# Prompt attention of a hybrid decoder layer: from one head a step to both kv heads a step

## The chip, the cores and the metric

The kernel runs on one core of one Trainium2 chip. The metric is the device time of one execution in microseconds, taken as the median of the runs.

## What is computed

One step of a one-layer hybrid decoder: 1024 prompt tokens and 8 decode tokens go through RMSNorm, one input projection, two parallel head groups (sparse attention with three branches, and a gated linear recurrence), an output projection, a SwiGLU feed-forward and a gated embedding. All of it is fp32. The change lies in the attention of the prompt tokens alone. There are 8 query heads of 64 columns; 4 of them share each of the 2 kv heads (k), and g numbers the 4 within a kv head. For 1024 prompt tokens the top 16 of 16 selected blocks are all blocks, so the selected branch is plain causal attention:

```python
def masked_softmax(s, mask):
    s = jnp.where(mask, s.astype(jnp.float32), NEG_INF)
    return jax.nn.softmax(s, axis=-1) * mask
...
o_cmp, p_cmp = compressed_attention(q_a, kv_blocks, qpos)      # 63 compressed blocks
o_slc = selected_attention(q_a, kvs_all, top_idx, sel_ok, qpos)  # causal over up to 1024 keys
o_win = window_attention(q_a, kv_ext, win_kpos, qpos, win_prefix.shape[1])  # last 512 keys
o_nsa = (gate_a[:, :, 0] * o_cmp + gate_a[:, :, 1] * o_slc + gate_a[:, :, 2] * o_win)
```

## The kernel before

The prompt has 8 tiles of 128 tokens (QT = 8). `prompt_attention` is called twice, as part 0 and part 1, with the scores of the decode tokens between them (`decode_scores`). Each part takes two of the four g: a hardware loop of two turns (`Fori(0, TURNS)`, register j) whose body is written out for 32 items. An item of `prompt_items` is one kv head k, one query tile i and one kind. A "slc" item holds the i + 1 key tiles of the causal branch; a "near" item holds the window branch (up to 5 key tiles, first tile masked by `window_add`, last by `causal_add`) and behind it one more tile of 128 columns for the compressed blocks. Kinds alternate, and near items take the query tiles from the last to the first, so that a short one meets a long one.

For one item: TensorE multiplies the queries by the keys into the PSUM half `m.pair[n % 2]` (L1257, L1260); VectorE adds the masks in PSUM (L1370), takes the maximum of each row (L1379, L1380) and makes the bias of the exponential (L1385); ScalarE takes the exponential with its row sum (L1324, L1327); GpSimd zeroes the barred compressed blocks of a near item (L1346); TensorE turns the probabilities tile by tile (L1272) into the two banks `turn_bank`; VectorE copies the first four turned tiles to SBUF and ScalarE the rest (L1307, L1314); TensorE multiplies them by the values (L1285, L1288); VectorE divides by the row sum, applies the gate and adds into `out_pair` (L1399 to L1416). Scores, probabilities and output banks each have two buffers, so two items are in flight, and TensorE's order is scores of n+1, product of n-1, turn of n.

Both kv heads of a query lie in one tile of 128 partitions, 64 each. So that a product sees one head alone, each turn of the loop copies the queries of a head into its half of a zeroed tile:

```python
nc.vector.tensor_copy(query[half, k], m.q_a[half, bass.ds(j + part * TURNS, 1), 0:SEQ] ...)   # L1423
```

The zeroing (L1356, once a part), this copy, the copy of the gates (L1425) and, at the end of a turn, the copy of `out_pair` to `o_nsa` (L1439) stand outside the 32 items. `prepare_attention` loads four masks (L1144) and ends when they have landed. While a part runs, SP fetches 112 pages of 64 KB for the decode tokens (L1173).

Of the kernel before, what the change touches and what calls it, by code (L numbers as in the profile page):

```python
# [42 lines left out]
BLOCK32 = 32  # L43

# [1088 lines left out]
def prepare_attention(nc, m):  # L1133

    with ExitStack() as stack:
        sem = phase(nc, stack)
        done = sem("gates_done")
        masks_in = sem("attention_masks_in")
        block = stack.enter_context(nc.Block())

        @block.sync
        def _(sp):
            for target, source in zip(m.masks, ("causal_add", "window_add", "cmp_add", "cmp_keep")):
# [8 lines left out]
def prompt_items():  # L1152

    items = []
    for k in range(KVH):
        for i in range(QT):  # L1160
            items.append((k, i, "slc", 0, i + 1))
            o = QT - 1 - i
            first = max(0, o - WINDOW // P)
            items.append((k, o, "near", first, o + 1 - first))
    return items
# [11 lines left out]
def prompt_attention(nc, m, part, cache):  # L1177
# [6 lines left out]
    with ExitStack() as stack:  # L1184
# [11 lines left out]
        items = prompt_items()  # L1196
        N = len(items)
        work = m.over_work()
        TURNS = GQA // 2
        query = over("query_pair", [P, KVH, SEQ])  # L1200
        probs = over("probs", [P, 2, SEQ])
        probs_t = over("probs_turned", [P, 2, QT, P])
        out = over("out_pair", [P, QT, KVH, HEAD])
        gate = sb("gate_pair", [P, QT, KVH, 3])
        top, bias, total = sb("score_max", [P, 2, 2]), sb("exp_bias", [P, 2, 2]), sb("exp_total", [P, 4, 2])
        coefficient = sb("branch_coefficient", [P, 4, 2])
        causal, beyond, cmp_add, cmp_keep = m.masks
        pages_in = sem("pages_in")
        cleared = sem("queries_cleared")
        staged = sem("pair_staged")  # L1210
# [12 lines left out]
        added = sem("window_branch_added")  # L1223
        combined = sem("branch_combined")
        written = sem("pair_written")
        block = stack.enter_context(nc.Block())

        def is_near(n):
            return items[n][2] == "near"

        def key_tiles(n):

            return items[n][4] + is_near(n)

        def nears(n):
            return sum(is_near(x) for x in range(n))

        NEARS = nears(N)

# [7 lines left out]
        def _(pe):  # L1247
            def scores(j, n):
                k, i, kind, first, tiles = items[n]
# [4 lines left out]
                keys = m.k_win if is_near(n) else m.k_slc  # L1254
# [4 lines left out]
                if is_near(n):  # L1259
                    last = nc.tensor.matmul(pair[:, tiles * P:(tiles + 1) * P], lhs, m.kc_prompt[:],  # L1260
                                            start=True, stop=True)
                last.then_inc(scores_done, 1)

            def turn(j, n):
                if is_near(n):
                    pe.wait_ge(probs_masked, j * NEARS + (nears(n) + 1))
                pe.wait_ge(probs_ready, j * N + (n + 1))
                if n >= 1:
                    pe.wait_ge(kept_act, j * N + n)
                    pe.wait_ge(kept_dve, j * N + n)  # L1270
                for t in range(key_tiles(n)):
                    last = nc.tensor.transpose(m.turn_bank[t // 4][:, (t % 4) * P:(t % 4) * P + P],  # L1272
                                               probs[:, n % 2, t * P:(t + 1) * P], m.identity[:])
                last.then_inc(turned, 1)

            def product(j, n):
                k, i, kind, first, tiles = items[n]
                pe.wait_ge(kept_act, j * N + (n + 1))
                pe.wait_ge(kept_dve, j * N + (n + 1))
                if n >= 2:  # L1280
                    pe.wait_ge(combined, j * N + (n - 1))
                o = m.bank[6 + n % 2]
                v, at = (m.kv_b, 128) if is_near(n) else (m.kv_a, 384)
                for t in range(tiles):
                    last = nc.tensor.matmul(o[:, 0:P], probs_t[:, n % 2, t], v[:, first + t, at:at + P],  # L1285
                                            start=t == 0, stop=t == tiles - 1)
                if is_near(n):
                    last = nc.tensor.matmul(o[:, P:2 * P], probs_t[:, n % 2, tiles], m.vc_prompt[:],  # L1288
                                            start=True, stop=True)
# [12 lines left out]

        def keep_turned(copy, n, b):

            t0, t1 = 4 * b, min(key_tiles(n), 4 * b + 4)
            if t0 < t1:
                return copy(probs_t[:, n % 2, t0:t1],  # L1307
                            m.turn_bank[b][:, 0:(t1 - t0) * P].rearrange("p (t q) -> p t q", q=P))
            return None

        @block.scalar
        def _(act):
# [3 lines left out]
            with act.Fori(0, TURNS) as j:  # L1316
                for n in range(N + 1):
                    if n < N:
                        act.wait_ge(bias_ready, j * N + (n + 1))
                        if n >= 2:  # L1320
                            act.wait_ge(turned, j * N + (n - 1))
                        w = items[n][4] * P
                        if is_near(n):
                            nc.scalar.activation(probs[:, n % 2, w:w + P], m.pair[n % 2][:, w:w + P], ACT.Exp,  # L1324
                                                 scale=SCALE, bias=bias[:, n % 2, 1:2],
                                                 accum_out=total[:, n % 4, 1:2])
                        nc.scalar.activation(probs[:, n % 2, 0:w], m.pair[n % 2][:, 0:w], ACT.Exp, scale=SCALE,  # L1327
                                             bias=bias[:, n % 2, 0:1],
                                             accum_out=total[:, n % 4, 0:1]).then_inc(probs_ready, 1)
                    if n >= 1:  # L1330
                        act.wait_ge(turned, j * N + n)
                        if n >= 3:
                            act.wait_ge(product_done, j * N + (n - 2))
                        last = keep_turned(copy, n - 1, 1)
                        if last is not None:
                            last.then_inc(kept_act, 1)
                        else:
                            act.sem_inc(kept_act, 1)  # L1338

        @block.gpsimd  # L1340
        def _(pool):
            def mask_blocks(j, n):

                w, i = items[n][4] * P, items[n][1]
                pool.wait_ge(probs_ready, j * N + (n + 1))
                nc.gpsimd.tensor_tensor(probs[:, n % 2, w:w + P], probs[:, n % 2, w:w + P],  # L1346
                                        cmp_keep[:, 56 - 8 * i:56 - 8 * i + P], ALU.mult).then_inc(probs_masked, 1)

            with pool.Fori(0, TURNS) as j:
                for n in range(N):  # L1350
                    if is_near(n):
                        mask_blocks(j, n)

        @block.vector
        def _(dve):
            nc.vector.memset(query[:], 0.0).then_inc(cleared, 1)  # L1356
            dve.wait_ge(cleared, 1)

            def mask_steps(n):
                return 1 if not is_near(n) else 3 if items[n][4] == 5 else 2  # L1360

            MASKS = sum(mask_steps(n) for n in range(N))

            def maximum(j, n):
                k, i, kind, first, tiles = items[n]
                dve.wait_ge(scores_done, j * N + (n + 1))
                pair, w = m.pair[n % 2], tiles * P

                def add(a, mask):
                    nc.vector.tensor_tensor(pair[:, a:a + P], pair[:, a:a + P], mask, ALU.add).then_inc(masked, 1)  # L1370

# [1075 lines left out]
```

## Time and profile before

| | us |
|---|---|
| median of 3 runs | 2458.67 (2458.37 to 2462.81) |
| profiled execution, its own time | 2462.74 |
| span of the profiled execution | 2460.9 |
| part 0 of the prompt attention | 845.70 to 1070.6 of the span |
| part 1 of the prompt attention | 1128.7 to 1352.7 of the span |
| share of the span busy: TensorE, VectorE, ScalarE, GpSimd | 86%, 43%, 25%, 2% |

PE is TensorE's matmul, PEld its weight load, DVE VectorE, ACT ScalarE, POOL GpSimd, SP SyncE. An fp32 matmul runs as two passes, and each has a MATMUL and a LDWEIGHTS record; a transpose is one pass. The records of passes overlap, so a group's busy time is the union, and the distance of two starts tells what a pass costs. PEclk is the clock that TensorE was granted, 1.00 for 2.4 GHz and 0.50 for 1.2 GHz, averaged over a stretch. Averages over the whole span say little here: the two parts are 18% of it, and the stages beside them have other limits.

### The profile page before, as it was taken

Reading aid. Unit: us, or ns where it says so; the run is one execution under the profiler, and the core shown is the slowest. Engines: PE = TensorE matmul, PEld = TensorE weight load, DVE = VectorE, ACT = ScalarE, POOL = GpSimd, SP = SyncE. Lnnn points to the kernel's source line nnn. Section 1 sums busy time; section 2 is a strip of 40 time slices with the busy share of each in tenths; the row PEclk is TensorE's granted clock in tenths of the full one; section 3 lists DMA queues with packets and bytes.
Section 4 is the critical chain, followed back from the end, with each engine's and each line's share of the span. In section 5 each row is a group of like instructions: output and inputs, shape, how many; then the busy total and the mean of one; then the engine's idle time right before and its main releaser. Section 6 shows DMA issues by size and latency. Waiting matters only on the chain. (4 is left out here: it accounts for less than half of the span.)

```text
span 2460.9 us, 37511 instructions
## 1 busy us (share of the span) xinstructions
PE 2115.6 (86%) x12893; PEld 1917.0 (78%) x12893; DVE 1046.6 (43%) x2465; ACT 608.5 (25%) x1333; POOL 47.3 (2%) x81
## 2 busy tenths in 40 slices
PE   4988989877999687856878479999999999999985
PEld 3976878666888566734766279999999998999885
DVE  6215733133000187847878235333233322334645
ACT  4213401201111133312323323332011210112442
POOL 2000000000000000000000000000000000000000
PEclk9988999887999799987989689999999999999998
DMA  3010021333222011011110131111111111111112
GB/s 108 33 34 1 1 94 43 112 123 86 77 68 68 18 49 50 11 62 31 51 40 0 53 129 43 43 51 43 43 44 50 43 43 36 55 41 39 49 43 80
DMA packets 97919, 128.43 MB, mean 52 GB/s; under 512 B 14145, under 2 KB 77786, under 8 KB 97002
## 3 DMA queue, kind: packets, MB, share of 16 engines
q1 hardware_dynamic: 89242, 118.98, 15.4%
q10 hardware_dynamic: 8592, 8.42, 1.0%
q8 instruction: 40, 0.66, 0.1%
q14 instruction: 45, 0.37, 0.0%
HBM read 118.12 MB, written 13.44 MB: 53 GB/s over the span
## 5 line engine op out<-in xcount | busy, mean ns | idle before, releaser
L312 PE MATMUL banks<-normed_high,dense_high 128*128 128x344 f32 x1248 | 401.8, 322 | 18.6 <-DVE ple_result L2140 11.2
L313 PE MATMUL banks<-normed_low,dense_high 128*128 128x344 f32 x1248 | 399.4, 320 | 0.0
L314 PE MATMUL banks<-normed_high,dense_low 128*128 128x344 f32 x1248 | 399.2, 320 | 0.0
L312 PE MATMUL banks<-xn_high,dense_high 128*128 128x344 f32 x720 | 234.4, 326 | 33.8 <-DVE dense_low L304 25.6
L312 PEld LDWEIGHTS banks<-normed_high,dense_high 128*128 128x128 f32 x1248 | 235.2, 188 | 21.6 <-DVE ple_result L2140 13.2
L313 PEld LDWEIGHTS banks<-normed_low,dense_high 128*128 128x128 f32 x1248 | 235.2, 188 | 0.3 <-issue 0.2
L314 PEld LDWEIGHTS banks<-normed_high,dense_low 128*128 128x128 f32 x1248 | 235.2, 188 | 0.0
L313 PE MATMUL banks<-xn_low,dense_high 128*128 128x344 f32 x720 | 232.8, 323 | 0.0
L314 PE MATMUL banks<-xn_high,dense_low 128*128 128x344 f32 x720 | 232.8, 323 | 0.0
L294 ACT ACTIVATE dense_high<-dense_raw 128x1024 fp32r<-128x1024 f32 (+1 forms) x92 | 90.3, 981 | 552.3 <-PE banks L314 496.9
L1044 PE MATMUL banks<-cache_rows,compress_w 128*128 128x256 f32 x1024 | 224.0, 380 | 1.6 <-DMA cache_rows<-in_cache_cmp 1.6
L1044 PEld LDWEIGHTS banks<-cache_rows,compress_w 128*128 128x128 f32 x1024 | 193.4, 190 | 27.4 <-DMA cache_rows<-in_cache_cmp 1.7
L312 PEld LDWEIGHTS banks<-xn_high,dense_high 128*128 128x128 f32 x720 | 138.2, 192 | 34.7 <-issue 25.7
L2032 DVE TENSOR_TENSOR h<-banks,h 128x344 f32 (+1 forms) x96 | 49.5, 515 | 210.6 <-PE banks L314 210.5
L314 PEld LDWEIGHTS banks<-xn_high,dense_low 128*128 128x128 f32 x720 | 138.1, 192 | 0.0
L313 PEld LDWEIGHTS banks<-xn_low,dense_high 128*128 128x128 f32 x720 | 138.0, 192 | 0.0
L304 DVE TENSOR_TENSOR dense_low<-dense_raw,dense_high 128x1024 fp32r<-128x1024 f32 (+1 forms) x92 | 104.1, 1132 | 63.0 <-ACT dense_high L294 62.7
L1327 ACT ACTIVATE probs<-banks,exp_bias 128x640 f32<-128x640 f32 (+7 forms) x128 | 89.1, 696 | 130.8 <-DVE exp_bias L1385 130.8
L1099 DVE TENSOR_TENSOR cache_hidden_before<-banks,cache_high_half 128x128 f32<-128x128 f32 x64 | 15.6, 286 | 219.8 <-ACT cache_high_half L1116 219.8
L1272 PE MATMUL banks<-identity_sb,probs 128*128 128x128 f32 x592 | 88.8, 279 | 21.6 <-POOL probs L1346 21.6
L1257 PE MATMUL banks<-k_slc_t,query_pair 128*128 128x512 f32 (+2 forms) x192 | 76.1, 507 | 34.3 <-DVE gate_pair L1425 34.3
L1285 PEld LDWEIGHTS banks<-kv_a,probs_turned 128*128 128x128 f32 x576 | 71.4, 192 | 42.3 <-ACTq L1338 25.4
(352 smaller groups left out, 3499.1 us busy)
## 6 DMA issues: line engine op xcount, KB each, us to landing
dense_raw<-in_w_gate_up SPq DMA_DIRECT2D x44, 512.0 KB, 3.4
cache_rows<-in_cache_cmp SPq DMA_DIRECT2D x128, 128.0 KB, 2.0
dense_raw<-in_w_down SPq DMA_DIRECT2D x16, 512.0 KB, 3.5
x_chunk<-in_x SPq DMA_DIRECT2D x8, 516.0 KB, 3.6
h<-in_x ACTq DMA_DIRECT2D x1, 4128.0 KB, 13.8
out_y<-result SPq DMA_DIRECT2D x8, 516.0 KB, 3.0
recurrent_raw<-in_w_feature SPq DMA_DIRECT2D x8, 512.0 KB, 3.5
query_raw<-in_w_feature SPq DMA_DIRECT2D x8, 512.0 KB, 3.6
```

Source lines behind the costliest of these rows:

```text
L294: self.nc.scalar.activation(self.high[:, s, 0:n], self.raw[:, s, 0:n], ACT.Copy).then_inc(self.high_ready[s], 1)
L304: self.nc.vector.tensor_tensor(self.low[:, s, 0:n], self.raw[:, s, 0:n], self.high[:, s, 0:n].bitcast(F32), ALU.subtract).then_inc(self.re ...
L312: self.nc.tensor.matmul(out, self.high[:, s, k], high[:, k, cols(g)], start=k == 0, stop=False)
L313: self.nc.tensor.matmul(out, self.high[:, s, k], low[:, k, cols(g)], start=False, stop=False)
L314: last = self.nc.tensor.matmul(out, self.low[:, s, k], high[:, k, cols(g)], start=False, stop=k == n - 1)
L1044: last = nc.tensor.matmul(out, w1[:, c, l, s, f * P:(f + 1) * P], moving, start=s == 0, stop=s == PAIRS - 1)
L1099: last = nc.vector.tensor_tensor(before[:, u % 2, k].rearrange("p (a n) -> p a n", a=pages), low, high[:, k, 1:n_half + 1].rearrange("p (a ...
L1257: last = nc.tensor.matmul(pair[:, a:b], lhs, keys[:, first * P + a:first * P + b], start=True, stop=True)
L1272: last = nc.tensor.transpose(m.turn_bank[t // 4][:, (t % 4) * P:(t % 4) * P + P], probs[:, n % 2, t * P:(t + 1) * P], m.identity[:])
L1285: last = nc.tensor.matmul(o[:, 0:P], probs_t[:, n % 2, t], v[:, first + t, at:at + P], start=t == 0, stop=t == tiles - 1)
L1327: nc.scalar.activation(probs[:, n % 2, 0:w], m.pair[n % 2][:, 0:w], ACT.Exp, scale=SCALE, bias=bias[:, n % 2, 0:1], accum_out=total[:, n % ...
L2032: nc.vector.tensor_tensor(h, m.bank[3 * s + g][:, 0:G], h, ALU.add).then_inc(banks_free[s], 1)
```

## The change

A unit now takes both kv heads of one g at one query tile, and the two turns of the loop are written out, 32 units in each part. The scores of kv head 0 go to the first half of the score banks and those of head 1 to the second, each as a product over the 64 partitions of its head (row tiles of the array), with no zeroed copy of the queries. The compressed blocks take 64 columns in place of 128. VectorE's mask, maximum, bias, reciprocal and weighting each take both heads in one instruction; for near units a mask of 192 columns per query tile (`near_add`) joins the causal and the compressed mask. The two score halves hold one unit, where they held two items. ScalarE now copies the first four turned tiles, VectorE the rest. The value product takes the 64 columns of its own head. GpSimd adds the weighted branches into `o_nsa`, and zeroes blocks only in the first query tile.

```diff
-            def scores(j, n):
-                if n >= 2:
-                    pe.wait_ge(probs_ready, j * N + (n - 1))
-                lhs = query[:, k, i * P:(i + 1) * P]
-                pair = m.pair[n % 2]
+            def scores(u):
+                g, i, kind, first, tiles = units[u]
+                if u >= 1:
+                    pe.wait_ge(probs_ready, 2 * u)
+                keys = m.k_win if is_near(u) else m.k_slc
                 for a in range(0, tiles * P, 512):
                     b = min(a + 512, tiles * P)
-                    last = nc.tensor.matmul(pair[:, a:b], lhs, keys[:, first * P + a:first * P + b],
-                                            start=True, stop=True)
+                    for k in range(KVH):
+                        half = slice(k * HEAD, (k + 1) * HEAD)
+                        last = nc.tensor.matmul(m.pair[k][:, a:b], m.q_a[half, g, i * P:(i + 1) * P],
+                                                keys[half, first * P + a:first * P + b], start=True, stop=True)
...
+                    last = nc.tensor.matmul(o[:, 0:HEAD], probs_t[:, k, t], v[:, first + t, at:at + HEAD],
                                             start=t == 0, stop=t == tiles - 1)
...
-            with pe.Fori(0, TURNS) as j:
-                pe.wait_ge(staged, j * 3 + 3)
-                scores(j, 0)
-                for n in range(N + 1):
-                    if n + 1 < N:
-                        scores(j, n + 1)
-                    if n >= 1:
-                        product(j, n - 1)
-                    if n < N:
-                        turn(j, n)
+            for u in range(U + 1):
+                if u >= 1:
+                    turn(u - 1, 0)
+                if u >= 2:
+                    product(u - 2, 1)
+                if u < U:
+                    scores(u)
+                if u >= 1:
+                    turn(u - 1, 1)
+                    product(u - 1, 0)
+            product(U - 1, 1)
...
+            for u in range(U + 1):
+                if u < U:
+                    exponentials(u, 0)
+                if u >= 1:
+                    keep(u - 1, 1)
+                if u < U:
+                    exponentials(u, 1)
+                    keep(u, 0)
...
+            def maximum(u):
+                dve.wait_ge(scores_done, u + 1)
+                at = slice(w - P, w + BLOCKS) if is_near(u) else slice(w - P, w)
+                nc.vector.tensor_tensor(both[:, :, at], both[:, :, at], over_heads(near_add[:, i] if is_near(u) else causal[:]),
+                                        ALU.add).then_inc(masked, 1)
+                if mask_steps(u) == 2:
+                    nc.vector.tensor_tensor(both[:, :, 0:P], both[:, :, 0:P], over_heads(beyond[:]),
+                                            ALU.add).then_inc(masked, 1)
+                if is_near(u):
+                    nc.vector.tensor_reduce(top[:, u % 2, 1], both[:, :, w:w + BLOCKS], AX.X, ALU.max)
+                nc.vector.tensor_reduce(top[:, u % 2, 0], both[:, :, 0:w], AX.X, ALU.max).then_inc(max_ready, 1)
...
-            nc.vector.memset(query[:], 0.0).then_inc(cleared, 1)
...
-                       asb("cmp_add_sb", [P, 56 + P]), asb("cmp_keep_sb", [P, 56 + P]))
+                       asb("near_add_sb", [P, QT, P + BLOCKS]), asb("cmp_keep_sb", [P, BLOCKS]))
```

The order on TensorE before, in the middle of a loop body, from the turn of a near item of 5 key tiles to the turn of the next item (probs are the probabilities, probs_turned their turned copies, kc_prompt and vc_prompt the compressed keys and values, kv_b the window's values):

```order
L1272 MATMUL banks<-identity_sb,probs_4209 128x128 [waits turned_kept_by_vector0,turned_kept_by_scalar0,probs_ready0]
L1272 MATMUL banks<-identity_sb,probs_4209 128x128 x5
L1257 MATMUL banks<-k_win_t,query_pair_4208 128x512 [waits probs_ready0]
L1257 MATMUL banks<-k_win_t,query_pair_4208 128x128
L1260 MATMUL banks<-kc_prompt,query_pair_4208 128x128
L1285 MATMUL banks<-kv_b,probs_turned_4210 128x128 [waits branch_combined0,turned_kept_by_vector0,turned_kept_by_scalar0]
L1285 MATMUL banks<-kv_b,probs_turned_4210 128x128 x4
L1288 MATMUL banks<-vc_prompt,probs_turned_4210 128x128
```

The scores that follow the turn are those of the item two further on; the item between has its scores in the other half already. On TensorE now, from the scores of one slc unit to those of the next near unit:

```order
L1270 MATMUL banks<-k_slc_t,q_a 128x512 [waits probs_ready0]
...
L1288 MATMUL banks<-identity_sb,probs_4208 128x128 [waits turned_kept_by_vector0,turned_kept_by_scalar0,probs_ready0]
L1288 MATMUL banks<-identity_sb,probs_4208 128x128 x4
L1292 MATMUL banks<-identity_sb,probs_4208 64x128
L1307 MATMUL banks<-kv_b,probs_turned_4209 128x64 [waits branch_weighed0,turned_kept_by_vector0,turned_kept_by_scalar0]
L1307 MATMUL banks<-kv_b,probs_turned_4209 128x64 x4
L1310 MATMUL banks<-vc_prompt,probs_turned_4209 128x64
...
L1288 MATMUL banks<-identity_sb,probs_4208 128x128 x3
...
L1270 MATMUL banks<-k_win_t,q_a 128x512 [waits probs_ready0]
```

Left out are the second score product (head 1), and the first rows of this unit's turn of head 0 and the near unit's product of head 1, which read as those shown. What moved: the scores of a unit wait for the last exponential of the unit just before it, and the turn of head 0 and the product of head 1 stand between that unit's first exponential and these scores.

On VectorE, a near item of 5 key tiles before:

```order
L1370 TENSOR_TENSOR banks<-banks,cmp_add_sb 128x128 [waits scores_done0]
L1370 TENSOR_TENSOR banks<-banks,window_add_sb 128x128
L1370 TENSOR_TENSOR banks<-banks,causal_add_sb 128x128
L1379 TENSOR_REDUCE score_max<-banks 128x1 [waits scores_masked0]
L1380 TENSOR_REDUCE score_max<-banks 128x1
L1385 TENSOR_SCALAR exp_bias<-score_max 128x2 [waits probs_ready0,max_ready0]
```

and a near unit of 5 key tiles now, for both heads:

```order
L1404 TENSOR_TENSOR banks<-banks,near_add_sb 128x2x192 [waits scores_done0]
L1407 TENSOR_TENSOR banks<-banks,window_add_sb 128x2x128
L1411 TENSOR_REDUCE score_max<-banks 128x2 [waits scores_masked0]
L1412 TENSOR_REDUCE score_max<-banks 128x2
L1415 TENSOR_SCALAR exp_bias<-score_max 128x4 [waits max_ready0]
```

Twelve instructions for two heads became five, over twice the elements each, and the first of them waits for the scores of both heads.

## Rows read from the trace of the kernel before

**Rows 1.** Windows: the two parts; busy us of each engine (instructions), PEclk, DMA share, GB/s.

```profile
845.70:1070.60 224.90, 186.40 (x1144) 146.73 (x1144) 174.93 (x571) 74.81 (x230) 14.61 (x32) 0.93 0.12 34
1128.70:1352.70 224.00, 186.35 (x1144) 147.30 (x1144) 175.13 (x571) 72.38 (x228) 14.61 (x32) 0.92 0.12 34
```

**Rows 2.** Timeline, TensorE, mid-loop: start, us, engine, line, operation, count, idle and releaser.

```profile
1041.49 0.84 PE L1272 MATMUL banks<-identity_sb,probs 128*128 128x128 f32 x6 [0.21 <-POOL probs L1346]
1042.17 1.02 PE L1257 MATMUL banks<-k_win_t,query_pair 128*128 128x512 f32 x2
...
1043.46 1.38 PE L1285 MATMUL banks<-kv_b,probs_turned 128*128 128x128 f32 x10
...
1046.74 1.28 PE L1285 MATMUL banks<-kv_a,probs_turned 128*128 128x128 f32 x10
1047.85 0.38 PE L1272 MATMUL banks<-identity_sb,probs 128*128 128x128 f32 x2
```

**Rows 3.** Timeline, start of part 0 and seam between its two loop turns.

```profile
849.38 0.80 PE L1257 MATMUL banks<-k_slc_t,query_pair 128*128 128x128 f32 x2 [16.15 <-DVE gate_pair L1425]
...
957.21 0.76 DVE L1439 COPY o_nsa<-out_pair 128x512 f32 x2
...
962.69 0.80 PE L1257 MATMUL banks<-k_slc_t,query_pair 128*128 128x128 f32 x2 [6.33 <-DVE gate_pair L1425]
```

**Rows 4.** Groups by form, VectorE: shapes, count, busy us, mean ns of one, idle before.

```profile
L1370 DVE TENSOR_TENSOR banks<-banks,causal_add_sb 128x128 f32<-128x128 f32 x64 | 18.6, 290 | 2.3 <-PE banks L1257 1.8
L1380 DVE TENSOR_REDUCE score_max<-banks 128x1 f32<-128x640 f32 x20 | 16.3, 815 | 0.1
L1380 DVE TENSOR_REDUCE score_max<-banks 128x1 f32<-128x1024 f32 x4 | 4.9, 1224 | 0.1
...
L1608 DVE TENSOR_REDUCE decode_small<-slc_scores 128x1 f32<-128x2049 f32 x1 | 2.3, 2286 | 0.0
```

**Rows 5.** Groups by form, ScalarE: exponential, its row sum, copy of turned tiles.

```profile
L1327 ACT ACTIVATION_READ_ACCUMULATOR probs<-banks,exp_bias 128x1 f32 x64 | 12.6, 197 | 0.0
L1324 ACT ACTIVATE probs<-banks,exp_bias 128x128 f32<-128x128 f32 x32 | 11.8, 368 | 76.9 <-DVE exp_bias L1385 76.9
...
L1314 ACT ACTIVATE probs_turned<-banks 128x512 f32<-128x512 f32 x4 | 2.4, 595 | 0.0
```

**Rows 6.** Timeline, one hand-over from VectorE to ScalarE.

```profile
1042.06 0.15 DVE L1385 TENSOR_SCALAR exp_bias<-score_max 128x1 f32<-128x1 f32 x1
...
1042.24 0.79 ACT L1327 ACTIVATE probs<-banks,exp_bias 128x640 f32<-128x640 f32 x1 [1.53 <-DVE exp_bias L1385]
```

**Rows 7.** Timeline, TensorE in other stages: 64 columns; column tiles (128*32); changing tile shapes.

```profile
808.75 1.00 PE L1058 MATMUL banks<-w_v,cache_hidden 128*128 128x64 f32 x8
...
1074.03 1.06 PE L1553 MATMUL banks<-kv_a,decode_q 128*32 128x512 f32 x1
1074.06 1.06 PE L1553 MATMUL banks<-page_slot,decode_q 128*32 128x512 f32 x1
...
244.45 1.15 PE L806 MATMUL banks<-hgrn_values,k_last_rows 32*128 32x128 f32 x8
245.53 1.06 PE L811 MATMUL banks<-hgrn_state,q_dec 128*32 128x128 f32 x8
```

**Rows 8.** Windows of 6 us in part 0 (columns as in rows 1).

```profile
855.00:861.00 6.00, 4.99 (x16) 3.72 (x17) 2.02 (x8) 1.84 (x7) 0.46 (x1) 0.50 0.17 48
885.00:891.00 6.00, 5.27 (x38) 4.35 (x37) 4.96 (x17) 2.15 (x8) 0.46 (x1) 1.00 0.21 58
903.00:909.00 6.00, 3.42 (x22) 2.41 (x21) 4.60 (x18) 1.55 (x7) 0.46 (x1) 1.00 0.19 54
909.00:915.00 6.00, 5.99 (x29) 4.37 (x29) 3.62 (x13) 1.27 (x6) 0.00 (x0) 0.72 0.17 46
```

**Rows 9.** DMA issues: tiles, queue, count, KB each, median us to landing.

```profile
p_raw<-in_p SPq DMA_DIRECT2D x1, 1032.0 KB, 5.0
...
cmp_keep_sb<-in_cmp_keep SPq DMA_DIRECT2D x1, 92.0 KB, 1.9
```

More of the change, by code:

```diff
@@ L1222, in prompt_attention, with is_near, key_tiles, second_banks @@
         coefficient_ready = sem("coefficient_ready")
-        added = sem("window_branch_added")
-        combined = sem("branch_combined")
-        written = sem("pair_written")
+        weighed = sem("branch_weighed")
+        added = sem("branch_added")
         block = stack.enter_context(nc.Block())
[L1228 to L1238, printed above, removed]
+        both = m.scores.rearrange("p (k w) -> p k w", k=KVH)
+        def is_near(u):
+            return units[u][2] == "near"
+        def key_tiles(u):
+            return units[u][4] + is_near(u)
+        def second_banks(n):
+            return sum(key_tiles(x // 2) > 4 for x in range(n))
+        def barred_units(u):
+            return sum(is_near(x) and units[x][1] == 0 for x in range(u))
+        def mask_steps(u):
+            return 1 if not is_near(u) else 2 if units[u][4] == 5 else 1
+        def seen(u):
+            return any(units[x][:2] == units[u][:2] for x in range(u))
+        def sums(u):
+            return sum(seen(x) + is_near(x) for x in range(u))
+        def rows_of(g, i):
+            return m.o_nsa[:, i].rearrange("p (k g d) -> p k g d", k=KVH, g=GQA)[:, :, g]
         @block.sync
@@ new lines, in scores, with turn @@
+                if is_near(u):
+                    for k in range(KVH):
+                        half = slice(k * HEAD, (k + 1) * HEAD)
+                        last = nc.tensor.matmul(m.pair[k][:, tiles * P:tiles * P + BLOCKS], m.q_a[half, g, i * P:(i + 1) * P],
+                                                m.kc_prompt[half, 0:BLOCKS], start=True, stop=True)
+                last.then_inc(scores_done, 1)
+            def turn(u, k):
+                n, tiles = 2 * u + k, units[u][4]
+                pe.wait_ge(probs_ready, n + 1)
+                if is_near(u) and units[u][1] == 0:
+                    pe.wait_ge(probs_masked, 2 * barred_units(u) + k + 1)
@@ L1274, in turn @@
-                last.then_inc(turned, 1)
[L1276 to L1283, printed above, removed]
+                                               probs[:, k, t * P:(t + 1) * P], m.identity[:])
@@ L1314, in copy @@
                 return nc.scalar.activation(to, source, ACT.Copy)
[L1316 to L1338, printed above, removed]
@@ L1354, in _ @@
+            for u in range(U + 2):
+                if u < U and is_near(u) and units[u][1] == 0:
+                    for k in range(KVH):
+                        bar_blocks(u, k)
+                if u >= 2:
+                    gather(u - 2)
         @block.vector
         def _(dve):
[L1356 to L1360 removed]
@@ L1447 @@
+            for u in range(U + 1):
+                if u < U:
+                    maximum(u)
+                if u >= 2:
+                    weigh(u - 2)
+                if u >= 1:
+                    keep(u - 1, 1)
+                if u < U:
+                    keep(u, 0)
+            weigh(U - 1)
 HEADS = KVH * GQA
@@ L2341, in constants @@
     c["window_add"] = np.where(k <= q, f(NEG), f(0))
-    keep = HALF * (np.arange(56 + P)[None, :] - 56) + 31 <= s
-    c["cmp_keep"] = keep.astype(f)
-    c["cmp_add"] = np.where(keep, f(0), f(NEG))
+    blocks = np.arange(BLOCKS)[None, :]
+    c["cmp_keep"] = (HALF * blocks + 31 <= s).astype(f)
+    c["near_add"] = np.stack([np.concatenate([c["causal_add"], np.where(HALF * blocks + 31 <= s + P * i, f(0), f(NEG))], axis=1)
+                              for i in range(QT)], axis=1)
     r = np.arange(P)
```

239 lines of the change are left out of this document (112 added, 127 removed).

## Prediction

> **What bounds the kernel now.** I read the windows of the two parts first. The attention takes 224.9 and 224.0 us, 448.9 us of the span, and in it TensorE is busy 186.4 us of 224.9, VectorE 174.9, ScalarE 74.8 [rows 1]. So TensorE and VectorE are both near full, and the timeline must tell which of them is waited for. In mid-loop it is TensorE: the turn of a near item starts at 1041.49, its scores, values, the next item's scores and values follow, and the next near turn starts at 1047.85 [rows 2]. That is 6.36 us for one slc and one near item, with a single wait of 0.21 us. VectorE finishes beneath that. The second thing to see is the seam: between the last copy of a loop turn at 957.21 and the next first score at 962.69 TensorE does nothing, as it does from the part's start at 845.70 to 849.38 [rows 3]. The third is the clock: 0.93 and 0.92 over the parts [rows 1], which is 2.4 GHz but for the starts and some slices.
>
> Outside the items a part spends 3.7 us before the first score, 5.5 at the seam and 0.8 in the last copy [rows 3], 10 us, so 20 in both. The items take 448.9 − 20 = 429 us. There are 128, and a unit of the change replaces two, so today's price of a unit is 429 / 64 = 6.7 us.
>
> **What goes outside the units.** The zeroing, the copies of queries, gates and results, and the seam go: −20 us. The masks get longer: `near_add` is 768 KB where `cmp_add` had 92 KB. A load of 92 KB lands after 1.9 us and one of 1032 KB after 5.0 [rows 9]; between them 768 KB takes about 4.2, and since it is issued one place before the last mask, the stage ends some 2 us later. Nothing covers that: +2, bounds 0 and 3. The 112 page loads have slack: all parts' transfers hold a DMA share of 0.12 [rows 1]. GpSimd's adds cost 0.46 us each by its 32 operations of today (14.61 us [rows 1]); 32 in a part are 15 us of some 250, on an engine nothing waits for, since three buffers stand between it and VectorE.
>
> **What a unit costs.** The new order makes a ring. One unit fills both score halves, so scores(u+1) wait for the last exponential of u; and on TensorE the turn of head 0 and the product of the unit before stand ahead of those scores. A unit thus costs scores + VectorE's mask and maximum + first exponential + ScalarE's copy of the other head's turned tiles + that turn + that product. Before, the second score half kept TensorE fed meanwhile. I price each link for the mean slc unit (4.5 key tiles) and the mean near unit (3.75 and the blocks).
>
> Scores: a pass of 512 columns takes 0.43 us with 0.17 more until its result is there (two of them 1.02 [rows 2]), so 0.107 a tile; two passes are 0.96 for slc and, with two weight-bound passes for the blocks, 1.02 for near. No row shows products on 64 rows beside each other. The nearest are products on 32 columns, which start 0.03 us apart and run 1.06 us each together [rows 7]; so I count the second head as free, and keep doubled scores as the other bound. Eight passes between changes of tile shape take 1.08 us from start to start [rows 7], against 0.86 at 0.107: a change costs 0.2. Slc: 0.96 + 0.17 + 0.2 = 1.33; near: 1.39.
>
> VectorE: 128 elements take 0.29, 640 take 0.82, 1024 take 1.22, 2049 take 2.29 [rows 4], that is 0.155 us and 1.04 us per 1000. Slc: mask on 256 elements 0.42, maximum over 2 x 576 1.35, bias 0.15 [rows 6], joins 0.08: 2.0. Near: mask on 384 0.56, window mask in half of the units 0.17, maxima 0.20 and 1.15, bias and joins 0.25: 2.3.
>
> ScalarE: an exponential of 128 columns takes 0.37, of 640 0.79, a copy of 512 0.60 [rows 5, 6]; row sums are read beside the next one, at 0.2 [rows 5]. Slc: 0.72, and 0.55 for the near unit's copy. Near: 0.30 + 0.65, and 0.50 for the slc copy.
>
> TensorE again: a turned tile takes 0.11 (six 0.64 from 1041.49 [rows 2]), so 0.50 and 0.52. A value pass has 64 columns now in place of 128. That saves nothing: eight passes of 64 columns on full weights take 1.00 us [rows 7] and ten of 128 take 1.28 [rows 2], which is 0.11 a pass in both once the 0.17 at the end is taken off. The slc unit carries the near product, 9.5 passes, 1.06; the near unit the slc one, 9 passes, 1.0. Six hand-overs at 0.03 to 0.08 (bias ended 1042.21, exponential at 1042.24 [rows 6]): 0.3.
>
> Slc: 1.33 + 2.0 + 0.72 + 0.55 + 0.5 + 1.06 + 0.3 = 6.5. Near: 1.39 + 2.3 + 0.95 + 0.5 + 0.52 + 1.0 + 0.3 = 7.0. The mean is 6.7, the same as today. VectorE's work falls by far more than that, but it was not the bound. What is late next is the ring.
>
> **The clock.** 2.9 us of a unit is TensorE's own work on the ring (1.33 + 0.5 + 1.06). The turn of head 1 and the product of head 0, 1.5 us, lie beneath VectorE. So at 2.4 GHz it is busy 4.4 of 6.7 us, where it was busy 83% of a part. At 1.2 GHz a unit takes 6.7 + 2.9 = 9.6 and TensorE is busy 8.9 of it. In part 0 a slice with 5.27 of 6 us busy had 1.00; a slice with 3.42 busy was followed by one at 0.72, busy throughout, and then it rose; a slice with 4.99 busy at half clock stayed at 0.50 [rows 8]. The new unit's share at full clock lies nearer to the slice after which the clock fell, its share at half clock nearer to the one after which it rose. So I expect it to alternate, half of the time at each level, a mean of 0.75. With c the share of units at half clock, 9.6 c = 0.5 (6.7 + 2.9 c), c = 0.41, and the mean unit takes 7.9 us: 64 × 7.9 = 505.
>
> **The sum.** 505 − 429 = +76 in the units, −20 + 2 outside: +58 us. The profiled execution's own time is 2462.74, 4.07 above the median of the runs shown; since the sum is a difference, I put it on the median: 2458.7 + 58 = **2517 us**. A quarter of the time at half clock gives 7.25 a unit, +17; three quarters 8.66, +107: this case's own range is 2476 to 2566.
>
> Every change of tile shape is charged once a unit above. The Trainium skill, TensorEngine Tiling (Array Packing), Key Properties, says that changing the mode drains TensorE. By that rule a near unit would be charged twice more, for turning 64 block columns and for their product, 0.4 × 32 = 13 us, and the forecast would be 2530; the trace agrees that a change costs 0.2 between other shapes, and shows none of these.
>
> **Rivals.** (1) The clock holds, and it gets faster. For it: no idle stretch of TensorE in the ring is longer than some 1.5 us, and before, single slices with 60% still show 1.00 [rows 8]. Against it: the slice after. It decides as soon as the mean clock is above 0.93, the level of before. Then a unit stays at 6.7, the loop at 429, and only −20 + 2 is left: 2441. The Trainium skill, TensorE: Matmul & The Clock Gate, Loop structure matters more than you think, notes of a vector copy out of PSUM between groups of matmuls that it "doesn't break PE warmth". By that rule the clock would hold and the time be 2441; the trace agrees only in part, since in the slice at 903 VectorE was busy 4.60 us and the clock fell behind it [rows 8].
> (2) The clock is lost nearly throughout, as in the first 12 us of a part: 64 × 9.6 = 614, +185 − 18, 2626.
> (3) The two heads' scores do not run beside each other, so that the change does not do what it is written for. Scores grow by 1.0 a unit: at full clock 7.7, +64 − 18 = 2505; at the mixed clock (PE work 3.9, half-clock unit 11.6, c = 0.4) 9.26, +164 − 18 = 2605.
> (4) Ring longer and clock better than thought, cancelling the saved staging: 2454 to 2476.
>
> **How the numbers follow.** Forecast 0.43, rival 1 0.19, rival 2 0.12, rival 3 0.15, rival 4 0.11. A measurement of this kernel tells about 0.2%, 4.9 us, from no change. Faster is rival 1 and a rest of a shorter ring: 0.22. Same is the lower half of rival 4 and edges of rival 1: 0.08. Slower is the rest: 0.70. The range reaches from rival 1 to rival 2 with its last 6 us left off: 2440 to 2620.
>
> **What would show it.** Each part should last about 253 us in place of 224.9, starting its scores within 1 us of the block, with a mean clock near 0.75 and half-clock slices in mid-loop. Scores of the two heads should start less than 0.1 us apart; TensorE should be seen waiting for exponentials; VectorE's busy time should fall from 175 us to some 110 a part; passes of 64 columns should stay 0.11 apart. I am wrong if the clock stays at 0.93, if scores start while the unit before is still in VectorE, or if the parts shorten by more than the 10 us of staging.

## The result, and the profile after

The changed kernel takes 2551.35 us (median of 4 runs, 2546.45 to 2556.20) against 2458.52 (2457.90 to 2462.81) for the kernel before on the same chip: a ratio of 1.0373, with a 95% interval of 1.0357 to 1.0389. It is 92.8 us slower; 58 were forecast. The profiled execution took 2546.45 us with a span of 2544.6, against 2462.74 and 2460.9 before, so the two traces differ by 84 us.

The windows of the two parts in the changed kernel, in the columns of [rows 1]:

```profile
845.70:1111.24 265.54, 209.51 (x1144) 176.14 (x1144) 100.75 (x252) 88.54 (x257) 15.70 (x36) 0.72 0.10 28
1168.53:1441.94 273.41, 218.88 (x1144) 185.52 (x1144) 100.77 (x252) 87.47 (x256) 15.70 (x36) 0.68 0.10 28
```

They last 265.5 and 273.4 us where [rows 1] have 224.9 and 224.0: 90 us more in the two parts, 6 less elsewhere. VectorE fell from 175 us busy to 101, and the parts still got longer. TensorE has the same 1144 matmul records and is busy 23 to 33 us longer, while its clock fell from 0.93 and 0.92 to 0.72 and 0.68.

One near unit of 5 key tiles at nearly full clock (0.97) in the second part, in time order. It begins with the first score pass of its head 0 and ends with that of the next unit:

```profile
1204.07 0.69 PE L1270 MATMUL banks<-k_win_t,q_a 64*128 64x512 f32 x1
...
1205.85 0.57 DVE L1404 TENSOR_TENSOR banks<-banks,near_add_sb 128x384 f32<-128x384 f32 x1 [3.77 <-PE banks L1275]
...
1206.99 1.48 DVE L1412 TENSOR_REDUCE score_max<-banks 128x2 f32<-128x1280 f32 x1
1208.50 0.17 DVE L1415 TENSOR_SCALAR exp_bias<-score_max 128x4 f32<-128x4 f32 x1
...
1208.70 0.32 ACT L1342 ACTIVATE probs<-banks,exp_bias 128x64 f32<-128x64 f32 x1 [5.11 <-DVE exp_bias L1415]
...
1209.78 0.49 ACT L1334 ACTIVATE probs_turned<-banks 128x384 f32<-128x384 f32 x1
...
1210.37 0.74 PE L1288 MATMUL banks<-identity_sb,probs 128*128 128x128 f32 x5 [3.48 <-ACT probs L1344]
...
1211.05 0.96 PE L1307 MATMUL banks<-kv_a,probs_turned 128*128 128x64 f32 x6
...
1211.93 1.23 PE L1270 MATMUL banks<-k_slc_t,q_a 64*128 64x512 f32 x2
```

Read it as a ring, a closed line of steps of which each waits for the one before. The scores take 1.78 us, VectorE 2.82, the first exponentials with their hand-over 1.11, ScalarE's copy for head 1 of the unit before 0.59 up to the turn, the turn 0.68 and the product of the unit before 0.88; then the next scores start, after 7.86 us. The prediction's terms, put together for 5 tiles and a product of 3, give about 7.7. The two large waits in it say the same from both sides: VectorE waited 3.77 us for scores, TensorE 3.48 us for an exponential.

What a unit costs at either level of the clock is read from windows that go from first score to first score. Three units of the changed kernel at 1.2 GHz:

```profile
1356.11:1365.96 9.85, 9.85 (x43) 8.21 (x43) 3.23 (x8) 2.75 (x6) 0.00 (x0) 0.50 0.01 2
1365.96:1376.00 10.04, 9.35 (x41) 8.55 (x41) 3.31 (x9) 3.13 (x10) 0.45 (x1) 0.50 0.00 0
1386.05:1395.60 9.55, 9.55 (x45) 9.12 (x45) 2.88 (x8) 2.91 (x10) 0.91 (x2) 0.50 0.00 1
```

The units of the same shapes (slc of 5 tiles, the near unit of 4 behind it, near of 3) at 2.4 GHz, from the first experiment below, whose passes stand in the same order and equally far apart:

```profile
902.71:909.58 6.87, 5.49 (x44) 4.50 (x43) 3.23 (x8) 2.75 (x6) 0.00 (x0) 1.00 0.17 48
1205.11:1212.37 7.26, 5.09 (x41) 4.63 (x40) 3.32 (x9) 3.03 (x10) 0.46 (x1) 1.00 0.16 45
925.81:932.59 6.78, 5.32 (x45) 4.93 (x44) 2.89 (x8) 2.81 (x10) 0.91 (x2) 1.00 0.17 48
```

So these units are 6.8 to 7.3 us at full clock and 2.8 to 3.0 more at half clock. At half clock TensorE is recorded as busy through nearly the whole of them, and the level stays 0.50.

### The profile page after: what moved, and what is told of

It reads as the page before. It is cut to its first block and busy times, and to the rows that moved or that the text cites. A ratio compares the mean times of both kernels' runs of the same rounds, so it can differ in the third digit from the quotient of the medians.

```text
span 2544.6 us, 35998 instructions
## 1 busy us (share of the span) xinstructions
PE 2164.8 (85%) x12893; PEld 1979.5 (78%) x12893; DVE 897.9 (35%) x1827; ACT 636.7 (25%) x1388; POOL 49.5 (2%) x89
## 5 line engine op out<-in xcount | busy, mean ns | idle before, releaser
L1045 PE MATMUL banks<-cache_rows,compress_w 128*128 128x256 f32 x1024 | 224.0, 380 | 1.5 <-DMA cache_rows<-in_cache_cmp 1.5
L1288 PE MATMUL banks<-identity_sb,probs 128*128 128x128 f32 x528 | 119.5, 371 | 107.4 <-ACT probs L1344 85.5
L1288 PEld LDWEIGHTS banks<-identity_sb,probs 128*128 128x128 f32 x528 | 82.6, 190 | 140.9 <-ACT probs L1344 112.0
L1307 PEld LDWEIGHTS banks<-kv_a,probs_turned 128*128 128x128 f32 x576 | 109.4, 284 | 0.9
L1307 PE MATMUL banks<-kv_a,probs_turned 128*128 128x64 f32 x576 | 109.3, 361 | 0.0
```

The lines of the kernel that those rows point to most:

```text
L1045: last = nc.tensor.matmul(out, w1[:, c, l, s, f * P:(f + 1) * P], moving, start=s == 0, stop=s == PAIRS - 1)
L1307: last = nc.tensor.matmul(o[:, 0:HEAD], probs_t[:, k, t], v[:, first + t, at:at + HEAD], start=t == 0, stop=t == tiles - 1)
```

## The experiments

All are timed against the kernel before, on one chip for each group (2461, 2459 and 2458 us there).

### 1. Products on 128 columns

```diff
-at = at + k * HEAD
-... matmul(o[:, 0:HEAD], probs_t[:, k, t], v[:, first + t, at:at + HEAD], ...)
+... matmul(o[:, 0:P], probs_t[:, k, t], v[:, first + t, at:at + P], ...)
```

The block product likewise; the output of head 1 lies 192 columns further on, so that VectorE's view of the useful halves stays regular.

> The changed kernel with value products on the 128 columns of both heads, as before, in place of 64; half of each result is not used. Passes of 64 and of 128 columns both start 0.11 us apart, so the ring of a unit keeps its length in TensorE's own work at full clock. Theory 1 (the ring sets 6.7 us a unit at full clock, and the rest of the loss is clock that is lost because TensorE does little): with more streamed per product the mean clock of the parts rises from 0.71 to about 0.85, a part falls from 265 to about 243 us, the time from 2551 to 2500 to 2515. Theory 2 (the clock follows the waits of TensorE alone, or the loss is ring alone): mean clock stays within 0.03 of 0.71, time 2546 to 2556. Theory 3 (wider products cost TensorE time): a unit at full clock gets longer, time above 2560.

Measured: 2483.06 us (2478.48 to 2486.82), ratio 1.0086 (1.0069 to 1.0103), 68 us less than the changed kernel. Its parts:

```profile
847.72:1081.73 234.01, 170.94 (x1144) 139.68 (x1144) 100.84 (x252) 88.16 (x257) 15.74 (x36) 0.89 0.11 32
1139.28:1377.85 238.57, 176.90 (x1144) 145.51 (x1144) 100.85 (x252) 86.90 (x256) 15.75 (x36) 0.86 0.11 32
```

Same count of instructions, same work on VectorE and ScalarE, the clock up from 0.72 and 0.68 to 0.89 and 0.86. Theory 1 holds, and the gain is larger than it said (2500 to 2515). Halving the columns of a product that takes no less time for it was not neutral: it cost 68 us, by the clock.

### 2. Scores ahead of the product

```diff
                 if u >= 1:
                     turn(u - 1, 0)
-                if u >= 2:
-                    product(u - 2, 1)
                 if u < U:
                     scores(u)
+                if u >= 2:
+                    product(u - 2, 1)
```

> The changed kernel with one swap on TensorE: the scores of the next unit stand ahead of the product of the unit before, behind the turn of head 0. Theory 1 (the ring scores, VectorE, first exponential, copy, turn, product is what a unit costs): about 1.0 us of product at full clock and 2.0 at half clock leaves the ring, 64 units, so 2551 falls by 65 to 100 us, to 2450 to 2485; the clock stays between 0.65 and 0.80. Theory 2 (a unit waits for VectorE or ScalarE work that the swap does not move, or for the second exponential): time within 10 us of 2551.

Measured: 2481.37 us (2476.31 to 2487.17), ratio 1.0079 (1.0062 to 1.0096), 70 us less than the changed kernel. Its parts:

```profile
847.69:1085.63 237.94, 206.77 (x1144) 164.06 (x1144) 101.68 (x252) 89.15 (x257) 15.70 (x36) 0.72 0.11 32
1142.84:1378.71 235.87, 205.75 (x1144) 161.64 (x1144) 101.68 (x252) 87.82 (x256) 15.67 (x36) 0.74 0.11 32
```

Theory 1 holds. The clock is 0.72 and 0.74, little changed, so nearly all of this gain is the ring's: 1.1 us a unit.

### 3. Both

> Both edits together: scores ahead of the product, and products on 128 columns. Theory 1 (ring and clock are two separate losses): a unit at full clock is about 6.0 us and the clock is above 0.85, a part takes 205 to 215 us, the time 2425 to 2450, below the 2458.5 of before. Theory 2 (they overlap, one edit takes what the other would): no better than the better of the two edits alone by more than 10 us.

Measured: 2418.13 us (2413.51 to 2423.23), ratio 0.9832 (0.9811 to 0.9854). The single gains are 68 and 70, together they give 133, and the time lies below what theory 1 said (2425 to 2450). The three units above, at full clock in this kernel:

```profile
892.49:898.28 5.79, 5.35 (x39) 4.25 (x40) 3.22 (x8) 2.60 (x6) 0.00 (x0) 1.00 0.19 55
1158.21:1164.39 6.18, 5.57 (x41) 4.36 (x40) 3.46 (x10) 3.17 (x11) 0.45 (x1) 1.00 0.18 53
910.95:916.43 5.48, 5.30 (x41) 4.36 (x40) 3.31 (x9) 2.96 (x11) 0.91 (x2) 1.00 0.17 48
```

Each is 1.1 to 1.3 us shorter than in experiment 1: the product has left the ring. Ring and clock are two losses.

### 4. The heads one after the other

```diff
-for a in range(0, tiles * P, 512):
-    b = min(a + 512, tiles * P)
-    for k in range(KVH):
-        half = slice(k * HEAD, (k + 1) * HEAD)
+for k in range(KVH):
+    half = slice(k * HEAD, (k + 1) * HEAD)
+    for a in range(0, tiles * P, 512):
+        b = min(a + 512, tiles * P)
```

> The changed kernel with the score chunks of head 0 all ahead of those of head 1, where chunk by chunk they alternated. It differs only in the 16 units of a part with more than 4 key tiles. Theory 1 (products over 64 rows of two heads run beside each other when they stand next to each other, and that is what the 64-row scores bring): 0.7 to 1.7 us more in each of these units at full clock, 14 us a part, twice that at half clock; time 2570 to 2605. Theory 2 (they do not run beside each other, or their length does not lie on the ring): within 8 us of 2551.

Measured: 2549.21 us (2548.78 to 2551.19), no difference from 2551. Theory 2's number, but not for its reason. The eight score passes of a unit of 8 tiles in the changed kernel, and in this one:

```profile
1279.65 1.99 PE L1270 MATMUL banks<-k_slc_t,q_a 64*128 64x512 f32 x8
```

```profile
1291.32 1.99 PE L1270 MATMUL banks<-k_slc_t,q_a 64*128 64x512 f32 x8
```

Eight passes of 0.43 us one after the other are 3.4 us; 1.99 is four and the 0.17 at the end, with 0.1 for the change of shape. In this trace too the eight start in pairs, 0.01 us apart: the passes of head 1 run beside those of head 0 although four of head 0 stand ahead of them in the program. The edit did not separate the heads, so it priced nothing; experiment 9 does.

### 5. The copies given back

VectorE copies the first four turned tiles again, ScalarE the rest, as before the change; VectorE's copy for head 1 stands right behind the maximum.

```diff
-keep_turned(copy, u, k, 0).then_inc(kept_act, 1)
+if key_tiles(u) > 4:
+    keep_turned(copy, u, k, 1).then_inc(kept_act, 1)
...
-if key_tiles(u) > 4:
-    keep_turned(nc.vector.tensor_copy, u, k, 1).then_inc(kept_dve, 1)
+keep_turned(nc.vector.tensor_copy, u, k, 0).then_inc(kept_dve, 1)
```

> The changed kernel with one part of the change undone: VectorE again copies the first four turned tiles of each head and ScalarE the rest; VectorE does its copy for head 1 right behind the maximum. Theory 1 (ScalarE's copy of 0.5 to 0.6 us between the two exponentials lies on the ring): 0.4 to 0.6 us less a unit, 64 units, 2551 falls by 25 to 40 us, to 2510 to 2526. Theory 2 (VectorE's own two copies, some 1.2 us a unit, come to lie on the ring in their place): 2545 or more.

Measured: 2535.99 us (2518.97 to 2546.48), ratio 1.0301 (1.0241 to 1.0361). The time lies between those of the two theories, and the interval reaches into that of the changed kernel: by itself this settles nothing. Experiment 8 has the same edit where the clock is steady.

### 6. Useless work

```diff
                     turn(u - 1, 1)
                     product(u - 1, 0)
+                    if u < U:
+                        for _ in range(5):
+                            nc.tensor.matmul(m.bank[6 + (u - 1) % 2][:, 384:384 + P], m.identity[:], m.identity[:], ...)
```

> The changed kernel with 5 useless products (identity by identity, 128 columns, 10 passes, 1.07 us at full clock and 2.1 at half) for each unit but the last, at the place where TensorE has finished the product of head 0 and waits for the first exponential. Nothing reads their result. Theory 1 (the clock is lost because TensorE waits there, and a unit at full clock costs what it did before the change): the mean clock of the parts rises from 0.70 to 0.80 or more, and the time falls in spite of the added work, to 2480 to 2530. Theory 2 (the clock does not answer to such work, or it costs as much as it brings): 2548 or more; if the clock stayed at 0.70 and the half-clock units were prolonged, up to 2600.

Measured: 2496.34 us (2494.51 to 2521.48), ratio 1.0176 (1.0112 to 1.0240), 55 us less with 310 more passes in each part. The parts:

```profile
845.10:1088.76 243.66, 209.64 (x1454) 183.69 (x1454) 100.85 (x252) 88.16 (x257) 15.69 (x36) 0.87 0.11 31
1146.53:1392.64 246.11, 211.78 (x1454) 185.15 (x1454) 100.88 (x252) 87.00 (x256) 15.70 (x36) 0.87 0.11 31
```

Theory 1 holds. Nothing but TensorE's filling changed, and the clock rose from 0.72 and 0.68 to 0.87.

### 7. The staging alone removed

The kernel before with its two turns written out; queries, gates and results used in place.

```diff
-lhs = query[:, k, i * P:(i + 1) * P]
+half = slice(k * HEAD, (k + 1) * HEAD)
+lhs = m.q_a[half, g, i * P:(i + 1) * P]
...
-with pe.Fori(0, TURNS) as j:
-    pe.wait_ge(staged, j * 3 + 3)
```

> The kernel before with one part of the change alone: its two turns written out, scores over the 64 rows of one head straight from the queries, gates read and results written in place, so the zeroing, the copies and the seam are gone; one head an item, two score halves, 128 block columns and 128-column products stay. Theory 1 (the 20 us of staging and seam lie on the path, changes of tile shape are free): 2438 to 2444. Theory 2 (each item changes the tile shape twice; at the 0.1 us a change that the changed kernel's rows show, 128 items in both parts cost 26 us where TensorE is the bound): 2455 to 2468. Theory 3 (at the 0.2 us that the prediction took): about 2490.

Measured: 2471.94 us (10 runs, 2453.74 to 2486.53), ratio 1.0043 (1.0015 to 1.0070). The part of the change that could only help, as it seemed, made the kernel before slower, by some 12 us (4 to 17 by the interval). TensorE's timeline in this kernel shows the price of the row tiles when one head has them to itself:

```profile
999.56 0.93 PE L1266 MATMUL banks<-identity_sb,probs 128*128 128x128 f32 x7
1000.42 1.98 PE L1251 MATMUL banks<-k_slc_t,q_a 64*128 64x512 f32 x4
1002.33 1.83 PE L1279 MATMUL banks<-kv_a,probs_turned 128*128 128x128 f32 x14
1003.99 0.38 PE L1266 MATMUL banks<-identity_sb,probs 128*128 128x128 f32 x2
```

At full clock, seven turned tiles at 0.11 are 0.77 us and the next group starts after 0.86; four score passes at 0.43 are 1.72 and took 1.91; fourteen product passes at 0.112 are 1.57 and took 1.66. Together 0.37 us an item for two changes of shape, where a head's scores on 128 rows change nothing. The Trainium skill, TensorEngine Tiling (Array Packing), Key Properties, says that changing the mode drains TensorE; these rows agree, at 0.19 us a change.

How much of it lies on the path depends on the stretch. Two pairs of items and one stretch of short items in the kernel before, and the same ones here:

```profile
987.47:993.84 6.37, 6.12 (x41) 4.82 (x40) 5.59 (x19) 2.63 (x8) 0.46 (x1) 1.00 0.18 51
1000.43:1006.43 6.00, 5.83 (x41) 4.87 (x40) 5.33 (x17) 1.91 (x5) 0.46 (x1) 1.00 0.00 0
1188.24:1209.20 20.96, 17.02 (x101) 12.88 (x100) 16.70 (x58) 6.65 (x21) 1.36 (x3) 0.92 0.17 49
```

```profile
981.05:987.42 6.37, 6.37 (x40) 4.83 (x39) 5.53 (x18) 2.71 (x9) 0.46 (x1) 1.00 0.19 54
994.02:1000.42 6.40, 6.40 (x41) 4.83 (x40) 5.49 (x17) 2.00 (x7) 0.46 (x1) 1.00 0.04 10
1184.34:1214.09 29.75, 27.74 (x101) 19.57 (x100) 16.96 (x58) 6.87 (x21) 1.37 (x3) 0.60 0.18 50
```

At full clock a pair grows by 0 to 0.4 us and not by the 0.74 of two items, so TensorE had some slack. The rest is in the stretches of short items; the one shown took 8.8 us longer, at a clock of 0.60 in place of 0.92. Theory 2 comes nearest (2455 to 2468). Why the clock is lost in that stretch here and not before was not tried.

### 8. Three edits

Experiments 1, 2 and 5 together.

> Scores ahead of the product, products on 128 columns, and the copies of the turned tiles given back to VectorE (first four) and ScalarE (rest). Theory 1 (the copy between the exponentials lies on the ring here too): 0.3 to 0.5 us less a unit than the two edits without it, 2418 falls to 2385 to 2400. Theory 2 (with the shorter ring TensorE or VectorE is the bound): 2410 to 2425.

Measured: 2392.99 us (2385.17 to 2394.70), ratio 0.9718 (0.9683 to 0.9753): faster than both kernels, by 66 us than before and by 158 than the changed one. Parts, and then the three units:

```profile
846.16:1035.93 189.77, 164.14 (x1144) 127.86 (x1144) 124.56 (x280) 69.70 (x229) 15.79 (x36) 0.94 0.14 40
1093.47:1284.00 190.53, 164.74 (x1144) 128.56 (x1144) 124.49 (x280) 68.55 (x228) 15.78 (x36) 0.95 0.14 40
...
1232.26:1237.84 5.58, 5.31 (x40) 4.25 (x40) 3.75 (x8) 2.16 (x6) 0.00 (x0) 1.00 0.17 47
1146.56:1152.42 5.86, 5.57 (x41) 4.36 (x40) 4.32 (x10) 2.54 (x11) 0.44 (x1) 1.00 0.19 56
1249.88:1255.15 5.27, 5.16 (x41) 4.33 (x40) 4.02 (x10) 2.48 (x10) 0.33 (x1) 1.00 0.00 0
```

Theory 1's time holds, though not its 0.3 to 0.5 a unit. The copy given back is worth 25 us here: 0.2 to 0.3 in these units, and a clock of 0.94 and 0.95 where experiment 3 has 0.92 and 0.90.

### 9. The heads held apart

The kernel of experiment 8 with the passes of head 0 all ahead of those of head 1, which alone changed nothing in experiment 4, and a wait between them.

```diff
+if k == 0:
+    last.then_inc(head_done, 1)
+    pe.wait_ge(head_done, u + 1)
```

> The kernel of the three edits (2393 us) with one wait more: TensorE starts the scores of head 1 only when those of head 0 are finished, by a semaphore. It prices what the two row tiles bring by running beside each other. Theory 1 (they run beside each other in full and stand on the ring): 0.96 to 1.02 us of passes and some 0.2 us for the wait, 1.2 us a unit, 64 units, 77 us: 2455 to 2485, so that nothing of the gain over the kernel before (2459) is left. Theory 2 (the score passes are short beside VectorE and hide): 2393 to 2410.

Measured: 2510.35 us (2508.85 to 2515.57), 117 us more than experiment 8. The first two of the three units, at full clock:

```profile
1217.37:1224.34 6.97, 6.65 (x40) 4.90 (x40) 3.75 (x8) 2.16 (x6) 0.00 (x0) 1.00 0.17 47
1224.34:1231.54 7.20, 6.85 (x42) 5.01 (x41) 4.32 (x10) 2.54 (x11) 0.44 (x1) 1.00 0.16 46
```

They are 1.39 and 1.34 us longer than in experiment 8, which is 86 to 89 us for 64 units; the rest goes with the clock of the parts, 0.86 and 0.84. Theory 1 holds, with its price too small (2455 to 2485). In the first of these units head 1 starts 1.40 us behind head 0. Its own passes, two at 0.43 and two at 0.11, are 1.08 of that; the other 0.3 is what the wait adds, so the passes side by side are worth 1.08 us in this unit. At the forecast's 0.96 to 1.02 for the mean unit that is some 63 us in all, about what the best version gains on the kernel before (66).

### 10. The narrow product in the kernel before

```diff
-matmul(o[:, 0:P], probs_t[:, n % 2, t], v[:, first + t, at:at + P], ...)
+matmul(o[:, k * HEAD:(k + 1) * HEAD], probs_t[:, n % 2, t], v[:, first + t, at + k * HEAD:at + (k + 1) * HEAD], ...)
```

> The kernel before with one part of the change alone: each item's value product streams the 64 columns of its own head and not the 128 of both. Passes stay 0.11 us apart. Theory 1 (the narrower product costs clock only where TensorE also waits; here it is fed from two score halves): clock of the parts stays above 0.88, time 2458 to 2480. Theory 2 (the narrower product costs the clock wherever it stands, as the 68 us that the wider one gave back to the changed kernel suggest): 2500 or more.

Measured: 2458.35 us (10 runs, 2453.65 to 2480.67), ratio 1.0007 (0.9972 to 1.0042). Its parts:

```profile
843.93:1069.06 225.13, 185.06 (x1144) 145.36 (x1144) 174.03 (x571) 74.83 (x230) 14.54 (x32) 0.91 0.12 33
1127.37:1352.37 225.00, 184.75 (x1144) 145.27 (x1144) 173.97 (x571) 72.65 (x228) 14.54 (x32) 0.91 0.12 33
```

Theory 1 holds: the same edit that costs 68 us in the new order costs nothing that can be measured in the old one. The old order differs in that its second score half keeps TensorE fed; that this is what spares the clock fits experiment 6, but no run gave the changed kernel a second pair of score halves.

## Why the prediction was right, and what in it was not

**The bound.** That VectorE's work was not what to save fits: it fell by 42% and the kernel got slower. By itself this does not price that work, since the ring came with it. That VectorE "finishes beneath" TensorE was too simple: in experiment 7 TensorE took 0.25 us more work in a pair of 6.37 without lengthening it, so TensorE had that much slack there, and was not alone the bound. What else was level with it was not tried.

**Outside the units.** The first score starts at 845.7 with the part, as forecast, and the seam is gone. The longer mask landed after 4.0 us (4.2 were estimated), and the preparing stage, from its first load to the part, took 5.9 us where it took 4.1: +2, as forecast. GpSimd was busy 15.7 us a part, 15 forecast.

**The unit at full clock.** 6.7 was forecast as the mean; the ring's links stand in the trace in the forecast order, and add up to 7.86 us where the forecast's terms give about 7.7. Two edits shorten it by the link that they touch. The product leaves the ring, 1.1 us (experiments 2 and 3). The copy only gets shorter, 0.2 to 0.3 (experiment 8): ScalarE still copies the tiles behind the fourth between the two exponentials, which in the unit of 4 key tiles takes 0.28 us in place of 0.59. Half clock adds 2.8 to 3.0, forecast 2.9.

**The clock.** This is the term that was most mis-sized. Forecast was a mean of 0.75, measured are 0.72 and 0.68. A clock of 0.72 means 56% of the time at half clock, 0.68 means 64%. With the forecast's own 6.7 and 9.6 us a unit, 32 units then take 258 and 266 us where 252.5 each was forecast: 19 us more. Behind the size lies a reason that the prediction missed. It read the clock from TensorE's busy share, and set down the 64-column product as neither gain nor loss. Experiment 1 shows that this product alone costs 68 us, and the windows at half clock show that the busy share misleads: 9.85 of 9.85 us busy, and the clock stayed down.

**The ends of the parts.** The parts last 539 us, and these 524 leave 15. Some 9 of them are a term that the sum lacks. Behind the last product that next scores would have waited for, the last unit still has a turn, two products and its sums, 4.4 us at half clock in each part. In the first part they run from the first of these rows to the end of the second, at 1111.24:

```profile
1106.86 0.42 PE L1288 MATMUL banks<-identity_sb,probs 128*128 128x128 f32 x1
...
1110.79 0.45 POOL L1383 TENSOR_TENSOR o_nsa<-o_nsa,weighted 128x128 f32<-128x128 f32 x1
```

The ring's price of a unit has no such end, while the 429 us of before, which were what was left of the parts, contain theirs. The last 6 us are 0.1 a unit.

**The rule on tile shapes.** By it the forecast would have been 13 us longer for the block products. The result is longer, but not by that mechanism. Where a near unit's last product stands before scores, both are on 64 rows, and the rows of the changed kernel show the second block pass starting inside the scores:

```profile
1204.06 0.32 PE L1310 MATMUL banks<-vc_prompt,probs_turned 64*128 64x64 f32 x1
...
1204.22 0.27 PE L1310 MATMUL banks<-vc_prompt,probs_turned 64*128 64x64 f32 x1
```

The score pass at 1204.07 starts 0.01 us behind the first and ahead of the second. One change serves both. In turning 64 columns (128*64) there is hardly one: the product behind 5 tiles and the block columns starts 0.68 us after the turn at 1210.37, and six at 0.11 are 0.66.

**The rivals.** Rival 1, the clock holds: it did not, and where it is raised by useless work the time falls by 55 us, which is the direction that the rival's price had. What spoke for it, that no idle stretch of TensorE is longer than some 1.5 us, does not come out of the forecast's own terms (6.7 less 2.9 and 1.5 leave 2.3), and the unit shown has one of 3.48. Rival 2: the clock is not lost throughout. Rival 3, no concurrency: the time alone would not exclude it, as 2551 lies within its 2505 to 2605; the 1.99 us of eight passes and experiment 9 do. Rival 4, cancelling: not the case.

## What to carry to other kernels

Merging steps of an engine that is nearly, but not alone, the bound can cost more than it saves when it takes the buffers that kept the other engines apart: count the ring that the merged step closes, link by link, before counting instructions. When such a ring leaves TensorE waiting, read the granted clock of the stretch and not only the busy time: here a wider product at the same pass distance, or even useless work, made the kernel faster. And take what need not stand between two dependent steps out of their line first: here three small edits turned 3.7% slower into 2.8% faster, with the one pair of score halves as it was.

## What was not expected of the hardware

Scores on the 64 rows of one head run beside those on the other half of the array even when four passes of the first head stand ahead in the program (1.99 us for eight passes either way). A change between 64 and 128 rows costs 0.19 us at full clock. TensorE can be recorded as busy through 20 us of units and stay at 1.2 GHz (9.85 and 9.35 us busy of 9.85 and 10.04), while the same units with products of 128 columns, busy 5.49 of 6.87 us, run at 2.4 GHz. The Trainium skill, TensorE: Matmul & The Clock Gate, Loop structure matters more than you think, has a vector copy between groups of matmuls leave the clock alone, where the next matmuls follow at once. In this ring they do not follow at once (3.48 us of waiting in the unit shown) and the parts ran at 0.72 and 0.68, so that case does not carry over to this one.
